# A down projection by seven block products: two rounds of a feed-forward joined into a two by two product

**Trace summary.** One profiled execution on the slowest core, in us unless ns is written; L12 is line 12 of the kernel. 1 busy time (PEld: TensorE's weight loads), 2 busy tenths in 40 slices (PEclk: granted clock), 3 DMA queues, 4 the chain that ended last, 5 costly groups with the idle time before them and its releaser, 6 DMA issues.

```text
span 1521.1 us, 18613 instructions
## 1 busy us (share of the span) xinstructions
PE 1470.7 (97%) x7119; PEld 1194.5 (79%) x7119; DVE 710.7 (47%) x1063; ACT 408.3 (27%) x829; POOL 865.7 (57%) x333
## 2 busy tenths in 40 slices
PE   3999999999999999999999999999999999999997
PEld 3788777778888888888898844789689888888886
DVE  6997156553741122112253886441517444454446
ACT  3101133332520111102243376452414111211113
POOL 1857453435755656565568996365154656565651
PEclk9999999999999999999999999999999999999999
DMA  9775222232323232323242300133023232322231
GB/s 344 287 276 193 94 83 70 70 111 83 111 98 110 83 111 83 111 84 111 83 147 92 97 6 1 59 135 112 0 84 106 89 104 90 102 91 101 93 101 66
DMA packets 91912, 162.45 MB, mean 107 GB/s; under 512 B 3469, under 2 KB 44353, under 8 KB 91841
## 3 DMA queue, kind: packets, MB, share of 16 engines
q1 hardware_dynamic: 88720, 155.20, 30.0%
q10 hardware_dynamic: 3121, 6.26, 1.3%
HBM read 159.35 MB, written 2.10 MB: 106 GB/s over the span
## 4 chain that ended last, share of the span: by engine, by line
PE 85%; DVE 8%; ACT 3%; DMA 2%; issue 1%; POOL 0%; DVEq 0%; SPq 0%; ACTq 0%; POOLq 0%
PE bank L708 26%; PE bank L709 26%; PE bank L710 26%; DVE bank L1690 2%; DMA ada_w<-in_w_ada 1%; DVE smx L2056 1%; PE bank L1117 1%; DVE x L1686 1%; DVE bank L1686 1%; PE bank L1187 1%; PE bank L1168 1%; PE bank L961 1%; PE bank L984 1%; ACT junk L1280 1%; PE bank L1144 0%
## 5 line engine op out<-in xcount | busy, mean ns | idle before, releaser
L623 POOL TENSOR_TENSOR w_lo<-w_raw,w_hi 128x2048 fp32r<-128x2048 f32 x119 | 553.9, 4654 | 9.9
L621 POOL TENSOR_SCALAR w_hi<-w_raw 128x2048 fp32r<-128x2048 f32 x119 | 231.6, 1946 | 565.8 <-DMA w_raw<-in_w_in 112.9
L708 PE MATMUL bank<-ht_hi,w_hi 128*128 128x512 f32 (+1 forms) x1200 | 443.2, 369 | 1.0 <-DVE ht_lo L1686 1.0
L709 PE MATMUL bank<-ht_hi,w_lo 128*128 128x512 f32 (+1 forms) x1200 | 440.3, 367 | 0.0
L710 PE MATMUL bank<-ht_lo,w_hi 128*128 128x512 f32 (+1 forms) x1200 | 440.0, 367 | 0.0
L708 PEld LDWEIGHTS bank<-ht_hi,w_hi 128*128 128x128 f32 x1200 | 226.5, 189 | 42.6 <-DVE ht_lo L1686 2.9
L710 PEld LDWEIGHTS bank<-ht_lo,w_hi 128*128 128x128 f32 x1200 | 226.5, 189 | 37.0
L709 PEld LDWEIGHTS bank<-ht_hi,w_lo 128*128 128x128 f32 x1200 | 226.6, 189 | 36.6 <-issue 0.5
L1690 DVE SCALAR_TENSOR_TENSOR uc<-bank,par,uc 128x511 f32<-128x511 f32 x88 | 66.0, 750 | 167.7 <-ACT uc L1656 166.2
L1686 DVE TENSOR_TENSOR facc<-bank,facc 128x512 f32<-128x512 f32 x104 | 72.0, 692 | 118.4 <-PE bank L710 110.5
L1656 ACT ACTIVATE uc<-bank,par 128x512 f32<-128x512 f32 x44 | 34.4, 781 | 257.6 <-PE bank L710 249.8
(11 more groups left out here) (258 smaller groups left out, 2000.4 us busy)
## 6 DMA issues: line engine op xcount, KB each, us to landing
w_raw<-in_w_in SPq DMA_DIRECT2D x27, 1024.0 KB, 5.0
ada_w<-in_w_ada SPq DMA_DIRECT2D x48, 512.0 KB, 7.4
w_raw<-in_w_up SPq DMA_DIRECT2D x22, 1024.0 KB, 4.9
w_raw<-in_w_mlp_in SPq DMA_DIRECT2D x16, 1024.0 KB, 5.2
w_raw<-in_w_mlp_out SPq DMA_DIRECT2D x16, 1024.0 KB, 4.9
w_raw<-in_w_down SPq DMA_DIRECT2D x11, 1024.0 KB, 4.9
w_raw<-in_w_out SPq DMA_DIRECT2D x8, 1024.0 KB, 5.0
w_raw<-in_w_mem_kv SPq DMA_DIRECT2D x8, 1024.0 KB, 5.2
```

The source lines that it names most:

```text
L621: g.tensor_scalar(w_hi[:, r], w_raw[:, r], 1.0, 1.0, ALU.mult, ALU.mult).then_inc(slab_hi, 1)
L623: g.tensor_tensor(w_lo[:, r], w_raw[:, r], w_hi[:, r].bitcast(F32), ALU.subtract).then_inc(slab_split, 1)
L708: inc_free(pe.matmul(o, ah, bh, start=start, stop=False))
L709: pe.matmul(o, al, bh, start=False, stop=False)
```

**Timings so far.**

| what | value |
|---|---|
| median time of three runs | 1522.53 us |
| span of the profiled execution | 1521.1 us |
| PE (TensorE matmul) busy | 1470.7 us, 97% |
| DVE (VectorE) busy | 710.7 us, 47% |
| ACT (ScalarE) busy | 408.3 us, 27% |
| POOL (GpSimd) busy | 865.7 us, 57% |
| chain that ended last | PE 85%, DVE 8%, ACT 3%, DMA 2% |
| first pass of a slab's split (L621, POOL, 128x2048) | 1946 ns |
| second pass of a slab's split (L623, POOL, 128x2048) | 4654 ns |
| granted TensorE clock, all 40 slices | 0.9 or more |
| one load of a down slab (1 MB) to landing | 4.9 us |

**Computes.**

```python
def conv_gated_ffn(h, w_up, ffn_dw, ffn_dw_b, w_down):
    u = jnp.einsum("bsd,df->bsf", h, w_up)
    u = dwconv_centred(u, ffn_dw, ffn_dw_b)
    gate, val = u[..., :D_FF_2], u[..., D_FF_2:]
    return jnp.einsum("bsf,fd->bsd", jax.nn.gelu(gate, approximate=True) * val, w_down)
...
        h = rmsnorm(x, norm_ffn_pre[l])
        y = conv_gated_ffn(h, w_up[l], ffn_dw[l], ffn_dw_b[l], w_down[l])
        x = x + rmsnorm(y, norm_ffn_post[l])
```

**Patch.** The first eight rounds are taken by pairs. For a pair the down projection is a product of a 512x512 by a 512x1024 matrix, cut into two by two blocks: 256 tokens, one round's 256 inner columns, 512 output columns. Seven block products replace eight. The sums of blocks are made in f32 by VectorE: three of the hidden values' (and s3 in the even round) in the last step of a round, four of the weights' (T1 to T4) at the start of a pair. Seven weight blocks of 128x1024 are split by GpSimd in place of two slabs. Each product is summed over the four pairs in SBUF (14 tiles of 128x512), and the sums are joined once, after the last pair. The order of TensorE is now gate, P1, up, P7, gate, P6, P2, up, P5, P4, P3; loops are unrolled; down weights of a pair are loaded outside the slab ring, in four transfers. The last three rounds keep the old form.

```diff
+FF2_PAIRS = (FF2_J - 3) // 2
+DOWN_STEPS = (("gate", 1), ("P1", 0), ("up", 1), ("P7", 0), ("gate", 2), ("P6", 0), ("P2", 0), ("up", 2), ("P5", 0), ("P4", 0), ("P3", 0))
...
+FFN_PLACES = (0, 1, 2, 3) + FF2_PAIRS * (4, 5, 2, 3, 6, 7, 2, 3, 0, 1, 6, 7, 4, 5, 2, 3, 6, 7, 4, 5, 6, 7) + (
+    4, 5, 6, 7, 2, 3, 0, 1, 6, 7, 4, 5, 0, 1, 2, 3, 6, 7, 4, 5, 2, 3, 0, 1)
...
+        B11, T3, B21, B22, T1, T2, T4 = range(7)
+        DN_ORDER = (B11, T3, T2, B21, T1, T4, B22)
+        WEIGHT_OF = {"P1": B11, "P2": B21, "P3": B22, "P4": T4, "P5": T1, "P6": T2, "P7": T3}
+
+        def dn_hi(w):
+            return dn_hi_all[:, {B11: 0, T1: 0, T3: 1, T4: 1, T2: 2, B21: 3, B22: 4}[w]]
...
# SyncE
+            def down_pair(i, h):
+                if i:
+                    down_tile(i - 1, ("P7", 0) if h == 0 else ("P3", 0), 1).wait_full(sp)
+                for c in range(2):
+                    sp.dma_start(dn_raw[:, 2 * h + c].rearrange("p (k n) -> p k n", k=2),
+                                 wd[:, 2 * (2 * i + h):2 * (2 * i + h) + 2, 512 * c:512 * c + 512]).then_inc(dn_loaded[h], 16)
...
# GpSimd
-            split_all(S0["ffn"] + 2, NSLAB)
+            def split_down(i, w):
+                n = len(DN_ORDER) * i + DN_ORDER.index(w)
+                g.wait_ge(t_made, 4 * i + {B11: 1, T1: 3, T3: 2, B22: 3, T2: 4, T4: 4, B21: 4}[w])
+                if w in (T1, T4):
+                    down_tile(i, ("P1" if w == T1 else "P7", 0), 1).wait_full(g)
+                g.tensor_scalar(dn_hi(w), dn_raw[:, w], 1.0, 1.0, ALU.mult, ALU.mult).then_inc(pool_step, 1)
+                st.count[pool_step.name] += 1
+                g.wait_ge(pool_step, st.count[pool_step.name])
+                g.tensor_tensor(dn_lo[:, w], dn_raw[:, w], dn_hi(w).bitcast(F32), ALU.subtract).then_inc(dn_split, 1)
+
+            n = S0["ffn"] + 2
+            for i in range(FF2_PAIRS):
+                for what in ("slab", "slab", B11, T3, "slab", T2, B21, "slab", T1, T4, B22):
+                    if what == "slab":
+                        split(n)
+                        n += 1
+                    else:
+                        split_down(i, what)
...
# TensorE
+            def product(i, name):
+                w = WEIGHT_OF[name]
+                pe.wait_ge(dn_split, len(DN_ORDER) * i + DN_ORDER.index(w) + 1)
+                wh, wl = (a.rearrange("p (k n) -> p k n", k=2) for a in (dn_hi(w), dn_lo[:, w]))
+                ah, al, c0 = ROWS_OF[name]
+                for m in range(2):
+                    t = down_tile(i, (name, 0), m)
+                    t.wait_free(pe)
+                    c = slice(c0 + m * P, c0 + m * P + P)
+                    for k in range(2):
+                        ins = mm3(t.ap[:], ah[:, k, c], al[:, k, c], wh[:, k], wl[:, k],
+                                  k == 0, k == 1)
+                    ins.then_inc(t.full, 1)
...
-            with pe.Fori(0, FF2_ROUNDS) as i:
-                ffn_up(t0 + 4, i)
-                all_taken(t0 + c for c in range(2))
-                ffn_down(t0 + 8, 0, i)
-                ffn_up(t0 + 16, i)
-                ffn_down(t0 + 20, 1, i)
...
+            for i in range(FF2_PAIRS):
+                for name, r in DOWN_STEPS:
+                    if r:
+                        narrow((gate_tiles if name == "gate" else up_tiles)(2 * i + r)[0], ht_hi, ht_lo, True)
+                    else:
+                        if name in ("P1", "P6"):
+                            all_taken(gate_tiles(2 * i + (name == "P6")))
+                        product(i, name)
...
# ScalarE
+                elif p == 0:
+                    if j:
+                        down_tile(j // 2 - 1, ("P5", 0), 1).wait_full(act)
+                    for c in range(2):
+                        act.wait_ge(gu_ready, j * 2 + c + 1)
+                        st.done(act.copy(a21[:, c], tiles[c].ap[:, 2 * P:T]), ffn_hi)
+                        st.done(act.copy(hf_hi[:, p, c, 0:2 * P], tiles[c].ap[:, 0:2 * P]), ffn_hi)
+                    for c in range(2):
+                        act.wait_ge(sums_ready, sums_made(j) + c + 1)
+                        st.done(act.copy(hf_hi[:, p, c, 2 * P:T], s3[:, c]), ffn_hi)
...
# VectorE
+                else:
+                    for c in range(2):
+                        a = tiles[c].ap
+                        v.wait_ge(ffn_hi, at + c + 1)
+                        tt(a21[:, c], a[:, right], a21[:, c], ALU.add, sums_ready)
+                        tt(hf_lo[:, p, c], a[:], hf_hi[:, p, c].bitcast(F32), ALU.subtract)
+                        tt(s3[:, c], a[:, right], s3[:, c], ALU.subtract, sums_ready)
+                        tt(a[:, left], a[:, left], s3[:, c], ALU.subtract, sums_ready)
+                    for c in range(2):
+                        a = tiles[c].ap
+                        v.wait_ge(ffn_hi, at + 2 + 3 * c + 3)
+                        tt(s1_lo[:, c], a21[:, c], s1_hi[:, c].bitcast(F32), ALU.subtract)
+                        tt(s2_lo[:, c], s3[:, c], s2_hi[:, c].bitcast(F32), ALU.subtract)
+                        tt(s4_lo[:, c], a[:, left], s4_hi[:, c].bitcast(F32), ALU.subtract, tile=tiles[c])
...
+            def join_products():
+                for m in range(2):
+                    p1, p2, p3, p4, p5, p6, p7 = (sum_of(f"P{n}", m) for n in range(1, 8))
+                    for o, a in ((p2, p1), (p6, p1), (p7, p6), (p6, p5), (p4, p7), (p5, p7), (p3, p6)):
+                        tt(o, o, a, ALU.add)
+
+            def weight_sums(i):
                 for h in range(2):
...
+                    v.wait_ge(dn_loaded[h], 32 * (i + 1))
+                    if h == 0:
+                        tt(dn_raw[:, T1], dn_raw[:, T3], dn_raw[:, B11], ALU.subtract, t_made)
+                    else:
+                        tt(dn_raw[:, T3], dn_raw[:, B22], dn_raw[:, T3], ALU.subtract, t_made)
+                        tt(dn_raw[:, T2], dn_raw[:, B22], dn_raw[:, T1], ALU.subtract, t_made)
+                        tt(dn_raw[:, T4], dn_raw[:, B21], dn_raw[:, T2], ALU.subtract, t_made)
...
+            ffn_conv(0, (0, 1, 2, 3))
+            ffn_gated(0)
+            ffn_split(0)
+            for i in range(FF2_PAIRS):
+                j = 2 * i + 1
+                weight_sums(i)
+                ffn_conv(j, (0, 1))
+                add_product(i, "P1")
+                ffn_conv(j, (2, 3))
+                ffn_gated(j)
+                add_product(i, "P7")
+                ffn_split(j)
+                ffn_conv(j + 1, (0, 1))
+                add_product(i, "P6")
+                add_product(i, "P2")
+                ffn_conv(j + 1, (2, 3))
+                add_product(i, "P5")
+                ffn_gated(j + 1)
+                add_product(i, "P4")
+                ffn_split(j + 1)
+                add_product(i, "P3")
+            join_products()
```

More of the change, by code:

```diff
@@ L61 @@
 FF2_J = FF2_C // 2
-FF2_ROUNDS = (FF2_J - 1) // 2 - 1
-LAST_UP, LAST_DOWN = 4 + 12 * (FF2_J - 2), 8 + 12 * (FF2_J - 2)
+FF2_PAIRS = (FF2_J - 3) // 2
+DOWN_STEPS = (("gate", 1), ("P1", 0), ("up", 1), ("P7", 0), ("gate", 2), ("P6", 0), ("P2", 0), ("up", 2), ("P5", 0), ("P4", 0), ("P3", 0))
+DOWN_AT = {step: 4 + 2 * n for n, step in enumerate(DOWN_STEPS)}
+PAIR_TILES = 2 * len(DOWN_STEPS)
+TAIL = 4 + PAIR_TILES * FF2_PAIRS
+LAST_UP, LAST_DOWN = TAIL + 12, TAIL + 16
 (V_G1, V_GM1, V_CW, V_NMIX, V_NMEM, V_MEMG, V_NFFN, V_CB, V_LNG, V_LNB, V_C, V_BADA) = (
@@ L73 @@
 SLABS = [("w_in", 12), ("pconv", 2), ("gates", 8), ("pattn", 2), ("w_out", 4), ("memkv0", 2),
-         ("mlp", 8 * FF1_Q), ("memkv2", 2), ("w_in2", 7), ("memkv4", 2), ("w_out2", 4), ("memkv6", 2), ("mem_q", 4), ("mem_o", 4), ("ffn", 3 * FF2_J)]
+         ("mlp", 8 * FF1_Q), ("memkv2", 2), ("w_in2", 7), ("memkv4", 2), ("w_out2", 4), ("memkv6", 2), ("mem_q", 4), ("mem_o", 4), ("ffn", 2 * FF2_J + 3)]
 TILES = [("cvec", 1), ("vec", 1), ("nt1", DC - 2), ("ada01", 2), ("nt1_last", 2), ("w_in", 24), ("ada25", 6), ("pconv", 8), ("att1", 10 * H1 + PAIRS),
@@ L79 @@
          ("w_out2", 8), ("nt4", 10), ("mem_q", 8),
-         ("attm", 8 * MH), ("mem_o", 8), ("nt5", 8), ("ffn", 4 + 12 * (FF2_J - 1))]
+         ("attm", 8 * MH), ("mem_o", 8), ("nt5", 8), ("ffn", TAIL + 24)]
 BY_HALVES = {"mlp": 16, "w_in2a": 8, "mem_q": 8}
 ROWS_FIRST = (0, 4, 1, 5, 2, 6, 3, 7)
-DOWN_BANKS = (6, 7, 4, 5, 2, 3, 0, 1)
+FFN_PLACES = (0, 1, 2, 3) + FF2_PAIRS * (4, 5, 2, 3, 6, 7, 2, 3, 0, 1, 6, 7, 4, 5, 2, 3, 6, 7, 4, 5, 6, 7) + (
+    4, 5, 6, 7, 2, 3, 0, 1, 6, 7, 4, 5, 0, 1, 2, 3, 6, 7, 4, 5, 2, 3, 0, 1)
 FILLED = {"nt2": 0, "nt3": 2, "nt4": 6}
@@ L109, in banks_of_tiles @@
             elif name == "ffn":
-                r = (k - 4) % 12 if k >= 4 else 0
-                q = k - r + DOWN_BANKS[r - 4] if r >= 4 else k
-                b = (first + ROWS_FIRST[q % BANKS]) % BANKS
+                b = (first + ROWS_FIRST[FFN_PLACES[k]]) % BANKS
             elif name in BY_HALVES and k % BY_HALVES[name] < BANKS:
@@ L306, in build @@
             p2b = sb("p2b", [P, NT, T], where=lend)
```

(213 more changed lines are left out.)

**Estimate beforehand.** TensorE was taken to bound the second feed-forward, with room on VectorE and GpSimd. From 1522.5 us, 10.8 saved on matmuls and 2 lost in the first pair gave about 1514.0 us, range 1510.5 to 1519.5.

**After the run.** Slower: a run takes 0.75% more time than it did.

| | before | after |
|---|---|---|
| median | 1523.25 us (4 runs) | 1534.8 us (4 runs, 1534.18 to 1535.0) |
| span of the profiled execution | 1521.1 us | 1532.4 us |
| PE matmuls in it | 7119 | 7071 |
| PE, DVE, POOL busy | 1470.7, 710.7, 865.7 us | 1467.0, 808.1, 919.2 us |

The ratio is 1.0075, 95% interval [1.0063, 1.0087]: slower by 11.5 us. The 48 matmuls are gone (12 for each of four pairs), and the time went up all the same.

The account below looks back on a forecast made before the run.

Parts of the forecast that it names:

- TensorE sets the time, and 12 matmuls less per pair are worth 10.8 us: Second feed-forward: TensorE always busy; 84 matmuls instead of 96 per pair save 2.7 us each, 10.8 us over four pairs.
- Added work on GpSimd binds nothing: GpSimd, per pair: four slab splits and seven half-sized ones cost about 49 us of 62, so nothing binds.
- VectorE's sums and low parts in front of product six take 7 us and just fit: VectorE behind the last up tile: about 7 us of sums and low parts, done before TensorE reaches product six.
- The whole chain: From last up tile to product six: ScalarE 1 us, convolution, gatings, product seven's accumulation, sums and low parts, 12.5 us.
- A margin of 1 us on paper: Before product six: VectorE's chain takes 12.5 us, TensorE arrives after product seven and a gate slab at 13.5 us.
- The price of 0.43 us: Forecast cost on VectorE of each block sum and each of their low parts.
- The four weight sums at 1.3 us each: VectorE, per pair: four sums of 128x1024, priced at 1.3 us by the nearest undisturbed row.
- The first pair loses 1.5 to 2.5 us: First pair: first weight split waits about 12.5 us, against 10.8 us of gate matmuls; 1.5 to 2.5 us lost.
- The strongest rival: SBUF-only VectorE operations run slow, 7 us become 11, product six waits 3 to 4 us; about 1528 us, slower 0.06.
- All outcomes on the slower side: The forecast's chance that the changed kernel is slower: 0.06, against faster 0.87 and within 0.2% 0.07.

**Why the prediction was wrong.**

It had forecast 1514 us (1510.5 to 1519.5), from 10.8 us saved and 2 us lost in the first pair. Measured: 1534.8.

**The main cause.** VectorE's low parts of S1 and S2, two of the block sums of the hidden values, read both operands from SBUF, and such an instruction waits while a GpSimd instruction is at work in SBUF. At just that time GpSimd ends the low pass of a slab and splits the weight sums T1 and T4. In the second pair the four instructions take 4.97 us instead of 1.7 (6.76 in the first), VectorE is through 16.2 us behind the last up tile, and TensorE is there after 13.5. Over the four pairs TensorE waits in front of product six for 4.6, 2.8, 2.8 and 2.8 us. With GpSimd held back until those low parts were made, and nothing else changed, the kernel took 1517.55 us. With the first operand of the four read from PSUM, which gives wrong low parts but the same work, and GpSimd left alone, it took 1516.22 us. So about 17 of the 20.8 us by which the forecast missed are this one contention, the half-clock matmuls behind two of the waits (3.4 us) among them.

The Trainium skill, "SBUF — State Buffer", section "Who interferes with whom", has this rule: "A DVE instruction with two SBUF inputs contends with a GpSimd instruction that reads SBUF". By that rule, the trace agrees: 425 ns with one operand in PSUM, 1194 and 1477 ns with both in SBUF, in the same stretch.

**TensorE sets the time, and 12 matmuls less per pair are worth 10.8 us: right.** With both kinds of wait removed (GpSimd held back, and the first pair's weight sums made earlier) the kernel took 1513.78 us, 10.0 us under its reference. Behind the eight rounds, where VectorE joins the products, TensorE has no wait in the changed kernel.

**Added work on GpSimd binds nothing: this is the step that failed.** About 49 us of 62 had been expected; it was busy for 45 to 55 of 60, and TensorE never waited for it in the later pairs. But its cost was counted against its own deadline only, and its effect on VectorE was put at nothing: 5.1 us of holding in the first pair and 3.3 in the second, in front of product six. So the overlap that was said to fit did not.

**VectorE's sums and low parts in front of product six take 7 us and just fit: wrong as a duration, right as work.** From the first block sum to the last low part the trace shows 10.4 us, of which 3.3 is waiting; 7.1 is work. The whole chain was put at 12.5 us and measures 16.2, or 12.9 without the waiting. A margin of 1 us on paper was the alarm: about 0.6 was left, and any contention had to show on the path in full. The price of 0.43 us was taken from a row with a PSUM operand and used for instructions that have none.

**The four weight sums at 1.3 us each: wrong, without effect in the later pairs.** One took 1.23 us where nothing held it, but the mean is 2.1. They lie where VectorE has time: TensorE had no wait there.

**The first pair loses 1.5 to 2.5 us: right in kind, too small.** Product one waited 3.1 us, and half-clock matmuls added 1.5. Two low parts of round 0 took 1.41 us instead of 0.9, and GpSimd's low pass of the first weight block 3.18 instead of 2.40, since it in turn overlapped VectorE's next weight sums. With these sums made before round 0's convolutions, and GpSimd held back as well, the wait fell from 3.1 to 0.2 us. The median went from 1517.55 us, with GpSimd held back alone, to 1513.78, but the intervals of these two overlap.

**The strongest rival named the mechanism's shape.** It said that operations with operands only in SBUF run at a slower rate, and gave 1528 us for it. The event was that one, but it is no rate: the length of each hold follows from GpSimd's instruction beside it, 0.2 to 2.1 us on the same 128x256. All outcomes on the slower side had 6% together and deserved far more, since two times for the same 128x1024 operation, 2.02 and 1.28 us, were in hand and the order of GpSimd's work was in the diff. It also left the clock out: 4.9 us of half-clock matmuls came on top of the waits.

**Shorter is not earlier.** With the addition of product seven moved behind the low parts, 1.6 us less on the chain, the kernel took 1532.75 us: the first low part was held until GpSimd's instruction ended, at the same moment as before.

Open: 1.2 of the 11.3 us by which the profiled span grew, and why the clock fell behind one wait of 2.8 us and not behind another. Behind the same 3.1 us wait of product one, the profile with GpSimd held back shows no slow matmul, and the profile with the operand in PSUM shows nine.

**What to carry to other kernels.**

When a change brings VectorE instructions with both operands in SBUF, write GpSimd's instructions beside them before pricing them: on a chain with 1 us of room, the price is the rest of GpSimd's instruction, not the element count. The cures are cheap where GpSimd has room: one wait that makes it begin later gave 17 us here. Reading one operand from PSUM gave as much in a kernel that computes other values; to use it, the f32 sums themselves would have to lie in PSUM, and no run here shows what that costs. In a trace, look for equal shapes with unequal means, and for ends that follow another engine's ends by a constant.

**What the runs showed of the hardware that was not expected.**

- A held VectorE instruction of 128x256 ended 0.26 to 0.29 us behind GpSimd's instruction, 15 times out of 16, though it needs 0.425 us by itself.
- Tiny copies are held too: 128x16 from SBUF to SBUF took 1430 ns in the mean after the change, against 199 ns before. Each of the eight from 1160 us on that took over 1 us ended 0.02 to 0.04 us behind an instruction of GpSimd; the copies of the group from before met at most its last 0.3 us. These copies have one input only, so two SBUF inputs are not the only way to be held.

```profile
L2112 DVE COPY par<-vec 128x16 f32 x7 | 1.4, 199 | 1.1 <-DVE facc L1686 1.1
```

- The hold works in both directions. GpSimd's low pass of 128x1024 took 2.40 us alone, and 3.25 us beside VectorE's weight sums:

```profile
1255.51 3.25 POOL L760 TENSOR_TENSOR dn_lo<-dn_raw,dn_hi_all 128x1024 fp32r<-128x1024 f32 x1
...
1271.79 2.40 POOL L760 TENSOR_TENSOR dn_lo<-dn_raw,dn_hi_all 128x1024 fp32r<-128x1024 f32 x1
```

The Trainium skill, "SBUF — State Buffer", section "SBUF: two separate sides", says that whichever of the two starts first keeps the shared pair of ports for the whole instruction and that the other waits. By that rule, the trace agrees: it has held instructions on both sides, while the first weight sum of pair four, with GpSimd idle, took 1.23 us.
